# Attention in a ring of three bank pairs, three steps in flight, band masks added by VectorE

### Which function is being tuned?

```python
# na_latent: 2-D neighbourhood (8 rows x 16 columns), learned bias per head
nb_logits = jnp.einsum('brqhd,brikhd->bhrqik', qg, k_blk).astype(jnp.float32) * scale + bias[None]
nb_logits = jnp.where(col_mask[None, None, None, :, None, :], nb_logits, NEG_INF)
ctx_logits = jnp.einsum('brqhd,blhd->bhrql', qg, ck).astype(jnp.float32) * scale
p = softmax_f32(jnp.concatenate([nb_logits, ctx_logits], axis=-1))
# swa_latent: rotary q, k; window of +-128 tokens; a sink logit per head
mask = (np.abs(kj - BLOCK - qi)[None] <= SWA_WINDOW) & (key_pos >= 0) & (key_pos < n)
band_logits = jnp.einsum('bnqkgd,bnjkd->bkgnqj', qb, k_band).astype(jnp.float32) * scale
band_logits = jnp.where(mask, band_logits, NEG_INF)
p = softmax_f32(jnp.concatenate([band_logits, ctx_logits, sink_col], axis=-1))
```

### What does the change do?

- S and the projections share one ring of three bank pairs, (0, 1), (2, 3) and (6, 7). Each S, and each one or two projections of a unit, takes the next pair; it waits until what used the pair before has been read.
- Three steps are issued ahead of PV, and the steps of the four head pairs of a branch form one queue, so that nothing is drained between head pairs, only at the end of a branch.
- Band steps go as the na steps do: VectorE scales the logits and adds a mask table of 512 columns for one head (used for both), and ScalarE takes the exponential of VectorE's tile. The identity products are gone.
- In each latent unit the second context step stands between the biased steps (context, biased, biased, context, biased, ...), where it was the second step.
- Rotary intermediates get a buffer of their own instead of VectorE's tile; this and the mask table lie where the neighbourhood values were. The table is loaded after the last unit of branch 0; the load of the branch 1 query weights is issued later than before.

```diff
-LOOK = 2
+LOOK = 3
+SLOTS = (0, 2, 6)
...
-            for pair in ((4 * t + 1, 4 * t - 1), (4 * t + 2, 4 * t + 4), (4 * t, 4 * t + 3)):
+            for m, pair in enumerate(((4 * t + 1, 4 * t - 1), (4 * t + 2, 4 * t + 4), (4 * t, 4 * t + 3))):
                 parts = [(mb, max(4 * t, mb - 1), min(4 * t + 3, mb + 1)) for mb in pair if 0 <= mb < 16]
-                own.append(Step(br, c, "band", t, sum(128 * (n1 - n0 + 1) for _, n0, n1 in parts), parts=parts))
+                own.append(Step(br, c, "band", t, sum(128 * (n1 - n0 + 1) for _, n0, n1 in parts), parts=parts, m=m))
+        own.insert(3, own.pop(1))
         own[0].first = own[-1].final = True
...
-    steps, units, biased = [], [], 0
-    steps_end = {}
+    steps, units, biased, steps_end = [], [], [], {}
+    slots = {"turn": 0, 0: None, 1: None, 2: None}
+    def slot(user):
+        i = slots["turn"] % 3
+        slots["turn"] += 1
+        before, slots[i] = slots[i], user
+        return SLOTS[i], before
+    def fillers(keys):
+        uses = []
+        b, before = slot(uses)
+        for j, key in enumerate(keys):
+            u = B.take(b + j, 2 if key in stores else 1)
+            u.step = before if isinstance(before, Step) else None
+            u_pj[key] = u
+            uses.append(u)
+            plan.append(("pj",) + key)
     for br in range(2):
-        for c in range(4):
-            if br == 0:
-                fill = ([(w, c + 1, t) for t in range(NT) for w in ("qn", "kn")] if c < 3
-                        else [("vs", 0, t) for t in range(NT)])
-            else:
-                fill = [("qs", c + 1, t) for t in range(NT)] if c < 3 else []
-                if c == 0:
-                    for t in range(NT):
-                        for w, i in (("ks", 0), ("ks", 1), ("qs", 0)):
-                            proj(w, i, t)
-            own = steps_of(br, c)
-            per_unit = len(fill) // NT
-            for i in range(len(own) + LOOK):
-                if i < len(own):
-                    s = own[i]
-                    s.no = len(steps)
-                    if s.kind == "na":
-                        s.bias_no = biased
-                        biased += 1
-                    steps.append(s)
-                    if s.first:
-                        units.append(s)
-                    s.unit = len(units) - 1
-                    plan.append(("S", s))
-                if i >= LOOK:
-                    s = own[i - LOOK]
-                    if s.first:
-                        for key in fill[:per_unit]:
-                            proj(*key)
-                        fill = fill[per_unit:]
-                    plan.append(("PV", s))
-            steps_end[br, c] = len(steps)
+        if br == 1:
+            for t in range(NT):
+                fillers([("ks", 0, t), ("ks", 1, t)])
+                fillers([("qs", 0, t)])
+        queue = [s for c in range(4) for s in steps_of(br, c)]
+        for i in range(len(queue) + LOOK):
+            if i < len(queue):
+                s = queue[i]
+                s.no = len(steps)
+                steps.append(s)
+                if s.kind in ("na", "band"):
+                    s.bias_no = len(biased)
+                    biased.append(s)
+                if s.first:
+                    units.append(s)
+                s.unit = len(units) - 1
+                s.slot, s.prev = slot(s)
+                steps_end[br, s.c] = len(steps)
+                plan.append(("S", s))
+            if i >= LOOK:
+                s = queue[i - LOOK]
+                if s.first:
+                    if br == 0:
+                        fillers([("qn", s.c + 1, s.t), ("kn", s.c + 1, s.t)] if s.c < 3 else [("vs", 0, s.t)])
+                    elif s.c < 3:
+                        fillers([("qs", s.c + 1, s.t)])
+                plan.append(("PV", s))
...
-        band = put("band", [128, 2, 128], BF16, R0 + 121856)
+        band = put("band", [128, 3, TILE], BF16, R0 + 110592)
+        ropet = put("ropet", [128, 4, 512], F32, R0 + 102400)
...
-        def s_slot(s):
-            return 2 * (s.no % 2)
         def s_banks(s):
-            return ps[:, s_slot(s):s_slot(s) + 2, 0:s.n]
+            return ps[:, s.slot:s.slot + 2, 0:s.n]
...
         def pe(e):
+            def step_read(s):
+                if s.kind in ("na", "band"):
+                    e.wait_ge(l_full, s.bias_no + 1)
+                else:
+                    e.wait_ge(p_full, s.no + 1)
             def fill(u, pairs):
+                if u.step:
+                    step_read(u.step)
                 if u.need:
                     e.wait_ge(ps_free[u.b], u.need)
                 n = len(pairs)
...
                             e.wait_ge(d_wvs, 16)
+                        if u.step:
+                            step_read(u.step)
                         e.wait_ge(ps_free[u.b], u.need)
...
                 elif what == "S":
                     s = p[1]
-                    sb0 = s_slot(s)
-                    if s.no < 2:
-                        for b in range(sb0, sb0 + 2):
+                    if s.prev is None:
+                        for b in range(s.slot, s.slot + 2):
                             e.wait_ge(ps_free[b], before_att[b])
-                    elif steps[s.no - 2].kind == "na":
-                        e.wait_ge(l_full, steps[s.no - 2].bias_no + 1)
+                    elif isinstance(s.prev, Step):
+                        step_read(s.prev)
                     else:
-                        e.wait_ge(p_full, s.no - 1)
+                        for u in s.prev:
+                            e.wait_ge(ps_free[u.b], u.done)
...
                         off = 0
                         for mb, n0, n1 in s.parts:
                             n = 128 * (n1 - n0 + 1)
-                            if n0 < mb:
-                                todo.append((off, 128, None, band[:, 0, :]))
-                            if n1 > mb:
-                                todo.append((off + n - 128, 128, None, band[:, 1, :]))
                             todo.append((off, n, ks[:, s.c // 2, mb * 128:(mb + 1) * 128], q[:, n0 * 128:(n1 + 1) * 128]))
                             off += n
                     for i, (off, n, kk, qq) in enumerate(todo):
                         for hh in range(2):
                             lo = slice(hh * 64, hh * 64 + 64)
-                            out = ps[:, sb0 + hh, off:off + n]
-                            if kk is None:
-                                mm = e.matmul(out, ident_b[:], qq, start=(i == 0), stop=False, skip_group_check=True)
-                            else:
-                                mm = e.matmul(out, kk[lo], qq[lo], start=(i == 0), stop=True, skip_group_check=True)
+                            mm = e.matmul(ps[:, s.slot + hh, off:off + n], kk[lo], qq[lo], start=(i == 0), stop=True,
+                                          skip_group_check=True)
                     mm.then_inc(s_full, 1)
...
-                    if s.kind == "na":
+                    if s.kind in ("na", "band"):
                         e.wait_ge(l_full, s.bias_no + 1)
                         e.activation(p_tile(s), l_tile(s), AF.Exp).then_inc(p_full, 1)
...
-                        e.stream_shuffle(tmpn[:, 2 * (n % 2), :], banks[u.b], [(j + 16) % 32 for j in range(32)]
+                        e.stream_shuffle(ropet[:, 2 * (n % 2), :], banks[u.b], [(j + 16) % 32 for j in range(32)]
                                          ).then_inc(r_dve, 1)
-                        e.tensor_tensor(tmpn[:, 2 * (n % 2) + 1, :], banks[u.b], csT[:, load % 2, 0, :], ALU.mult
...
-                elif what == "S" and p[1].kind == "na":
+                elif what == "S" and p[1].kind in ("na", "band"):
                     s = p[1]
                     k = s.bias_no
-                    if s.first or (s.t == 0 and s.seg == "t01"):
-                        e.wait_ge(d_bias[s.c % 2], 16 * (s.c // 2 + 1))
+                    if s.kind == "band":
+                        if s.c == 0 and s.t == 0:
+                            e.wait_ge(d_band, 16)
+                        table = band[:, s.m, 0:s.n].unsqueeze(1).to_broadcast([128, 2, s.n])
+                    else:
+                        if s.seg == "t01":
+                            e.wait_ge(d_bias[s.c % 2], 16 * (s.c // 2 + 1))
+                        table = bias[s.c % 2][:, :, SEG_AT[s.seg]:SEG_AT[s.seg] + s.n]
                     e.wait_ge(s_full, s.no + 1)
                     if k >= 2:
-                        old = [x for x in steps if x.bias_no == k - 2][0]
-                        e.wait_ge(p_full, old.no + 1)
-                    a0 = SEG_AT[s.seg]
-                    e.scalar_tensor_tensor(l_tile(s), s_banks(s), 0.125, bias[s.c % 2][:, :, a0:a0 + s.n], ALU.mult,
-                                           ALU.add).then_inc(l_full, 1)
+                        e.wait_ge(p_full, biased[k - 2].no + 1)
```

(51 more changed lines are left out.)

### What does the profiler show before the change?

One profiled execution on the slowest core, in us unless ns is written; L12 is line 12 of the kernel. 1 busy time (PEld: TensorE's weight loads), 2 busy tenths in 40 slices (PEclk: granted clock), 3 DMA queues, 4 the chain that ended last, 5 costly groups with the idle time before them and its releaser, 6 DMA issues.

```text
span 2094.3 us, 30085 instructions; the slowest of 8 cores (2074.5 to 2094.3 us)
## 1 busy us (share of the span) xinstructions
PE 1880.7 (90%) x9792; PEld 847.7 (40%) x9792; DVE 1155.0 (55%) x1719; ACT 665.4 (32%) x978; POOL 176.0 (8%) x225
## 2 busy tenths in 40 slices
PE   1689999999998696888888799999899999999996
PEld 0234444444443243334333344434344444444442
DVE  1356666666666624555332233335666666666667
ACT  2551111111114734765477522225511111111134
POOL 1000000000002210123633100000000000000000
PEclk9889999999999898999999999999999999999997
DMA  9912323222115253230211211144011111111103
GB/s 199 224 21 51 71 51 71 51 51 51 31 31 121 121 88 66 49 79 16 67 51 36 41 31 31 31 111 151 1 31 31 31 31 31 31 31 31 31 40 162
DMA packets 20740, 129.60 MB, mean 62 GB/s; under 512 B 5488, under 2 KB 6256, under 8 KB 11376
## 3 DMA queue, kind: packets, MB, share of 16 engines
q0 software_dynamic: 12560, 74.66, 20.2%
q1 hardware_dynamic: 8032, 53.02, 7.0%
HBM read 178.73 MB, written 23.59 MB: 97 GB/s over the span
## 4 chain that ended last, share of the span: by engine, by line
PE 77%; DVE 6%; ACT 6%; issue 5%; DMA 4%; POOL 1%; another core or an unknown queue 1%; DVEq 0%; ACTq 0%; POOLq 0%; SPq 0%
PE ps L506 35%; PE ps L520 18%; PE ps L463 16%; PE ps L657 3%; PE ps L492 2%; DMA wslot<-w_ada 2%; ACT sqb L771 2%; DVE tmpn L935 1%; PE ps L616 1%; DVE osb L947 1%; DVE tmpn L853 1%; ACT rstd L785 1%; DMA nv_na<-rstd 1%; ACT hT L734 1%; DVE xT L877 1%
## 5 line engine op out<-in xcount | busy, mean ns | idle before, releaser
L506 PE MATMUL ps<-hT,wslot 128*128 128x512 bf16 x3520 | 841.9, 382 | 18.1 <-ACT hT L734 12.0
L877 DVE SCALAR_TENSOR_TENSOR xT<-ps,scal,xT 128x512 f32<-128x512 f32 x880 | 620.8, 744 | 251.5 <-PE ps L520 250.5
L506 PEld LDWEIGHTS ps<-hT,wslot 128*128 128x128 bf16 x3520 | 345.9, 98 | 442.6 <-issue 33.7
L520 PE MATMUL ps<-actb,wslot 128*128 128x512 bf16 x1760 | 460.1, 384 | 8.7 <-DVE xT L877 8.7
L745 ACT ACTIVATE sgb<-ps 128x512 f32<-128x512 f32 x220 | 131.0, 597 | 908.1 <-PE ps L506 908.0
L520 PEld LDWEIGHTS ps<-actb,wslot 128*128 128x128 bf16 x1760 | 171.9, 99 | 222.0 <-issue 23.6
L866 DVE TENSOR_TENSOR actb<-ps,sgb 128x512 bf16<-128x512 f32 x220 | 151.8, 691 | 173.0 <-PE ps L506 165.8
L463 PE MATMUL ps<-hT,w_g 128*128 128x512 bf16 x640 | 146.4, 382 | 4.0 <-POOL yT L1077 4.0
L947 DVE COPY osb<-ps 64x512 f32<-64x512 f32 x80 | 55.1, 689 | 157.7 <-ACT rstd L785 156.2
L771 ACT ACTIVATE sqb<-ps 128x1024 bf16<-128x1024 f32 (+1 forms) x128 | 123.0, 1005 | 31.9 <-PE ps L616 31.8
L959 DVE TENSOR_TENSOR tmpn<-ps,tmpn 128x512 f32<-128x512 f32 x80 | 55.2, 691 | 125.3 <-PE ps L463 125.3
(11 more groups left out here) (105 smaller groups left out, 1109.5 us busy)
## 6 DMA issues: line engine op xcount, KB each, us to landing
adas<-w_ada POOLq DMA_DIRECT2D x17, 1024.0 KB, 10.0
wslot<-f1w POOLq DMA_DIRECT2D x11, 1536.0 KB, 12.4
wslot<-f2w POOLq DMA_DIRECT2D x11, 1536.0 KB, 10.4
xT<-x_fm SPq DMA_DIRECT2D x5, 2048.0 KB, 18.4
scrX<-xT SPq DMA_DIRECT2D x5, 2048.0 KB, 6.8
xT<-scrX SPq DMA_DIRECT2D x5, 2048.0 KB, 14.1
y_fm<-xT SPq DMA_DIRECT2D x10, 1024.0 KB, 3.9
csT<-c_cs SPq DMA_DIRECT2D x16, 512.0 KB, 3.7
```

The lines of the kernel that those rows point to most:

```text
L506: mm = e.matmul(banks[u.b], wv[:, c, j * 128:(j + 1) * 128], hT[:, c, tsl(t)], start=(c == 0), stop=(c == 7))
L520: mm = e.matmul(banks[u.b], wdv[:, j, dc * 128:(dc + 1) * 128], actb[k % 3][:, j, :], start=(j == 0), stop=(j == G - 1))
L877: e.scalar_tensor_tensor(xT[:, t, dc, :], banks[u.b], scal[:, ph, 2, dc, kind(t):kind(t) + 1], xT[:, t, dc, :], ALU.mult, ALU.add).then_in ...
```

### How fast was the old version?

| | before |
|---|---|
| time, median of 3 runs | 2097.15 us (2097.15 to 2099.44) |
| profiled execution, its own time | 2096.01 us |
| span of that execution, slowest core (1) | 2094.3 us |
| spans of the 8 cores | 2074.5 to 2094.3 us |
| busy share TensorE, VectorE, ScalarE, GpSimd | 90%, 55%, 32%, 8% |
| mean granted TensorE clock, core 1 | 0.962 |

### Faster or slower?

Change in run time: +0.25%.

The changed kernel takes 2103.51 us (median), the kernel before beside it 2098.96 us: a ratio of 1.0025 with a 95% interval of 1.0016 to 1.0035. It is slower by a quarter of a per cent. The forecast was 2062 us, faster. In some executions the cores of one die run at a lower granted clock throughout and take longer; the ratios leave these executions out, and of the one profiled with the masks back on TensorE only the four cores of the other die are used.

A forecast was written before the change was run, and what follows sets the result against it. Engines waiting in turn, then ScalarE's 119 us in branch 1, were taken to bound the attention: 2097 less 17 (branch 0) and 18 (branch 1) gives 2062 us, range 2038 to 2088 us, 8 times in 10; faster by over 0.2%: 0.88.

The forecast's parts named there:

- Branch 1: ScalarE becomes the limit, 85% busy, 158 to about 140 us: Window branch: ScalarE, its 119 us of work kept, becomes the limit, 85% busy instead of 75%; 18 us saved.
- sums of busy time by engine (102, 102 and 119 us: Window branch: expected busy time of about 102 us on TensorE, about 102 on VectorE and 119 on ScalarE.
- The identity products, 28.9 us of TensorE, go: Window branch: TensorE loses 28.9 us of mask products, leaving about 102 us; counts only through ScalarE becoming the limit.
- A third step in flight and no drain at six boundaries give back idle time; branch 0 179 to about 162 us: Neighbourhood branch: TensorE's 146.5 us of work stay as floor, its idle 32 us should halve; 17 us saved.
- Between the branches: 0: Stretch between the two branches: 42 us follow the rotary chain and GpSimd's 32.4 us of work, which stay; 0 saved.
- The other side as the prediction named it: Projections wait for exponentials, band steps pass another engine: 1 us in each of 40 units, near 2125 us; slower: 0.08.

### Why was the prediction wrong?

**The main cause.** In the window branch, the masks added by VectorE put a step of 1.2 us between the logits and their exponential, and that step lies on the chain that paces each unit (one head pair and one tile). Put into the kernel before by themselves, the VectorE masks took this branch from 155.6 to 176.4 us; taken out of the changed kernel, they brought it from 174.4 to 151.1 us; and with VectorE's mask step done for one of the two heads only (the other head's logits left out) it fell to 160.5 us. This loss of 21 to 23 us ate up all that the rest of the change wins, 11.8 us in branch 0, 1.2 us between the branches and 4.5 us in branch 1.

**How it costs the time.** In the changed kernel the five units of a head pair take 40.9 us at TensorE's full granted clock, and 38.0 us with the masks back on TensorE: some 8 us over the first three head pairs. The rest goes by the clock. TensorE waits 1.8 to 2.6 us at the end of most latent units, and after most of these waits its granted clock stands at 0.50 for the next products, which lie on the same chain; such a unit takes up to 1.5 us longer than the same unit at the full clock, 5.9 to 10.2 us by core. With the masks back on TensorE the clock didn't fall in these units. The remaining 3 to 5 us fall in the last head pair, where the clock is lowered with either kind of mask and the rows don't divide the two. So the masks are the cause in every run, and in the changed kernel a third to a half of their price is paid as a lower clock.

**Branch 1: ScalarE becomes the limit, 85% busy, 158 to about 140 us.** This step failed, and its sign with it: 174.4 us, ScalarE 68% busy. The prediction compared sums of busy time by engine (102, 102 and 119 us; VectorE's was the top of its own range of 92 to 102, and came out at 96.8) and took the largest as the limit. But the PSUM banks 4 and 5, in which a unit's outputs are summed, exist once, so that at each unit's end the next unit's value products wait for VectorE's copy out of them, and behind them in TensorE's order waits the unit's last product for logits. From there the work goes in series: logits, mask, exponential, value product, logarithm, copy. Engines with room don't shorten these ten microseconds. Even with the masks on TensorE, ScalarE was 78% busy and the branch took 151.1 us, not 140. The trace of the kernel before showed this gate too, as TensorE's 10.2 us of wait for VectorE's copies at the context products and 7.7 us at the others in branch 1; the prediction has no term for it. The Trainium skill, "Perfetto Trace Analysis", section "Optimization Strategy", says that the same gap repeating on an engine can mean too few buffers for the next tile; here the gap before the first value product of a unit, 2.6 us in the timeline, is of that kind, and the trace agrees. No run here has a second pair of output banks, so what one would give back is not shown.

**The identity products, 28.9 us of TensorE, go.** They went, and it bought nothing: taking the masks back to TensorE restores this work and makes the branch 23.3 us faster. On TensorE they cost 0.6 us per step (28.9 us for 48 steps), in one batch with the logits and without a hand-over to another engine; on VectorE a step costs 1.2 us.

**A third step in flight and no drain at six boundaries give back idle time; branch 0 179 to about 162 us.** The direction was right and most of the gain has another source: 180.7 to 168.9 us, 11.8 us where 17 were forecast. With the second context step put back to its old place, branch 0 took 176.2 us. So the new order of steps, to which the prediction gave no term, is worth 7.3 us, and the ring, the queue and the third step together only the 4.5 us that are left.

**Between the branches: 0.** It was 1.2 us less.

**The other side as the prediction named it** (band steps pass one engine more, 1 us in each of 40 units, and the projections wait in the ring) had half of it right. Per unit of the window branch the masks cost about 1.2 us (23.3 us over 20 units), and none of it in branch 0, whose steps passed VectorE before as well. No loss by the ring shows: with the masks back on TensorE both branches are faster than before. It got 8 chances in 100 with all else that is slower, and should have been weighed by the chain of one unit. That the total came out only 0.25% slower is the luck of two large terms that nearly cancel.

**Not the main cause: the order of the logarithm, or the clock by itself.** With the logarithm and the copies moved ahead of the next unit's band exponentials, the branch fell from 174.4 to 167.2 us only. With TensorE's products added back beside VectorE's masks, the granted clock rose to about 0.90 and the branch took 186.6 us. Put into the kernel before, VectorE's masks made a latent unit 1.7 us longer at the full clock. Within one execution of the changed kernel, the core at 0.89 took 168.7 us for the branch, and those at 0.82 took 173.7 to 175.3 us, in line with the price of the clock above.

### What carries over to other kernels?

When work moves from a full engine to one with room, follow one unit through all engines from one buffer's release to the next, and ask whether the moved work stands in that loop. If it does, its duration counts as often as it stands there: when 48 steps became shorter by 24.5 us together, the branch became 14 us shorter. Sums of busy time tell only what a stage can't fall below. A deeper queue didn't help past the buffer that exists once; here that was the pair of output banks. Look also at the clock inside the loop and not only at its mean: a longer wait of TensorE can be paid twice, once as the wait and once as slower products behind it. Of a change in several parts, measure the parts: here masks kept on TensorE with all the rest gave 0.9932, and the whole 1.0025.

### What did the runs show of the hardware?

TensorE's granted clock moved between its two levels, 1.2 and 2.4 GHz, within single units. In the changed kernel (core 4) TensorE was idle for 2.6 us up to 1069.9 us, its clock stood at 0.50 in the slices from 1070 to 1073 us and at 1.00 again at 1074 us; the two products with cached values issued at 1069.9 took 1.01 us, and two such at the full clock 0.60 us. In the first three head pairs it stayed at 1.00 after waits of 1.2 to 1.3 us; of 11 waits of 1.8 to 2.6 us it fell after 10 on core 4 and after 6 on core 2. The Trainium skill, "TensorE: Matmul & The Clock Gate", section "HAM oscillation — how this bites in real kernels", describes a matmul kernel whose TensorE falls back to the lower level in each round of its loop, after the wait for data; this trace agrees, with a wait for a copy in place of the data.

The mean over a branch follows from that: 0.95 while TensorE was busy for 131.1 of 158 us before, and 0.82 in the changed kernel, busy for 124.6 of 175.1 us. The number of products doesn't fix it: with the same products in the old order of the steps it was 0.87 to 0.90. Taking work from TensorE left its busy time almost the same (129.5 to 122.1 us on core 0, with some 29 us of products gone).

The same clock can cost or not: in the changed kernel a unit was up to 1.5 us longer when the clock fell; with VectorE's masks in the kernel before, it took 9.9 us at 0.83 and at 1.00.
